# Experts of a routed FFN in two sweeps: all gates and ups, then all downs by column block, with the last projection between them

## What was changed

The last passes beyond 31 keep the old form: a loop does gate, up, down and combine of one pass at a time; with these inputs it runs once, for expert 31. Experts 0 to 30 go in two sweeps. The first does gate and up of all of them and keeps the 31 hidden windows in SBUF. The second goes through the four column blocks of 512; in each, eight loads ("tiles") bring the block's columns of the downs of four experts (three in the last). A tile's matmuls put four experts' rows under each other in one bank, one copy moves them out, and two matmuls per tile, for all four experts together, accumulate in PSUM over the block's eight tiles; VectorE then adds the block to the residual rows once. During blocks 1 to 3 the last projection is done for the previous block's 512 rows of `w_ple_gate`, in eight bites: its 1 MB loads are put between the tile loads, and VectorE sums the four blocks' products. Eight bites remain behind the last tile. GpSimd copies the residual rows at the start and does the last multiplication by `g_final`. The core of the diff:

```diff
@@ -38,10 +38,19 @@
...
 FAR = 1024.0
...
+GROUP = 4
+STAGES = D // 512
+PER_STAGE = EXPERTS // GROUP
+TILES_DOWN = STAGES * PER_STAGE
+IN_LAST = SWEPT - GROUP * (PER_STAGE - 1)
+PER_BLOCK = 8
+EARLY_BITES = (STAGES - 1) * PER_BLOCK
+BITES_IN_TILE = {2: (0,), 3: (1, 2), 4: (3,), 5: (4,), 6: (5, 6), 7: (7,)}
 assert LATER <= WIN
 
...
@@ -385,61 +420,77 @@
...
-            sp.dma_start(slot_d[:, lower], second_down[:, lower]).then_inc(d_in, 16)
+            sp.dma_start(slot_d[:, lower], third_up[:, lower]).then_inc(d_in, 16)
             sp.wait_ge(gate_done, 1)
-            sp.dma_start(slot_d[:, upper], second_down[:, upper]).then_inc(d_in, 16)
+            sp.dma_start(slot_d[:, upper], third_up[:, upper]).then_inc(d_in, 16)
             sp.wait_ge(up_done, 1)
-            load_gate(2, slot_e, e_in)
-            sp.wait_ge(gate_done, 2)
-            load_up(2, slot_b, b_in)
+            load_gate(3, slot_e, e_in)
             sp.wait_ge(up_done, 2)
-            load_down(2, slot_c, c_in)
+            load_up(3, slot_b, b_in)
+            for m in range(4, SWEPT):
+                slot, landed_in = ((slot_c, c_in), (slot_e, e_in))[m % 2]
+                sp.wait_ge(gate_done, m - 1)
+                load_gate(m, slot, landed_in)
+                slot, landed_in = ((slot_d, d_in), (slot_b, b_in))[m % 2]
+                sp.wait_ge(up_done, m - 1)
+                load_up(m, slot, landed_in)
+
             sp.wait_ge(s["tab_ready"], 1)
-            last = sp.value_load(tab[0:1, PASSES:PASSES + 1], min_val=EXPERTS - 1, max_val=MAX_PASSES - 1)
-
-            with sp.Fori(3, last) as n:
-                e = sp.value_load(tab[0:1, bass.ds(n, 1)], min_val=0, max_val=EXPERTS - 1)
-                sp.wait_ge(gate_done, n)
+            ended = sp.value_load(tab[0:1, PASSES:PASSES + 1], min_val=2, max_val=MAX_PASSES - EXPERTS + 2)
+            with sp.Fori(1, ended) as k:
+                e = sp.value_load(tab[0:1, bass.ds(k + (SWEPT - 1), 1)], min_val=0, max_val=EXPERTS - 1)
+                sp.wait_ge(gate_done, k + (SWEPT - 1))
                 load_gate(e, slot_e, e_in)
-                sp.wait_ge(up_done, n)
+                sp.wait_ge(up_done, k + (SWEPT - 1))
                 load_up(e, slot_b, b_in)
-                sp.wait_ge(down_done, n)
+                sp.wait_ge(gate_done, k + SWEPT)
                 load_down(e, slot_c, c_in)
...
+            def load_piece(i):
+
+                if i >= 2:
+                    sp.wait_ge(lo_ready, DENSE + 2 * (i - 2) + 2)
+                else:
+                    sp.wait_ge(up_done, SWEPT)
+                sp.dma_start(piece_ring[i % 2], ple_pieces[i]).then_inc(ple_in[i % 2], 16)
+
+            for n in range(TILES_DOWN):
+                if n == 0:
+                    sp.wait_ge(gate_done, ended + (SWEPT - 1))
+                elif n == 1:
+                    sp.wait_ge(up_done, ended + (SWEPT - 1))
+                else:
+                    sp.wait_ge(tile_done, max(n - 2, 1))
+                c, g = divmod(n, PER_STAGE)
+                slot = tile_slots[n % 3]
+                if n == TILES_DOWN - 1:
+                    for f in range(FC):
+                        w = slice(IN_LAST * 512 * f, IN_LAST * 512 * (f + 1))
+                        sp.dma_start(slot[:, w], last_down[c][:, w]).then_inc(piece_in[f], 16)
+                elif g == PER_STAGE - 1:
+                    sp.dma_start(slot[:, 0:IN_LAST * D], last_down[c]).then_inc(tile_in[n % 3], 16)
+                else:
+                    sp.dma_start(slot, tiles_down[(PER_STAGE - 1) * c + g]).then_inc(tile_in[n % 3], 16)
+                if c and g in (1, 2, 5, 6):
+                    load_piece(4 * (c - 1) + (1, 2, 5, 6).index(g))
+            sp.wait_ge(tile_done, TILES_DOWN - 2)
             for n in range(4):
-                w = slice(D * n, D * (n + 1))
-                sp.dma_start(slot_c[:, w], w_down[one(e)].rearrange("e p f -> (e p) f")[:, w]).then_inc(piece_in[n], 16)
...
+            for m in range(SWEPT):
+                if m == PROJECT_AT:
+                    for v in range(2, 8):
+                        projected_out(v)
+                sweep_pass(m)
+                if m % GROUP == GROUP - 1 or m == SWEPT - 1:
+                    turned_weights(m // GROUP)
             act.wait_ge(s["tab_ready"], 1)
-            last = act.value_load(tab[0:1, PASSES:PASSES + 1], min_val=EXPERTS - 1, max_val=MAX_PASSES - 1)
-            with act.Fori(2, PROJECT_AT) as m:
...
+            for n in range(TILES_DOWN):
+                c, g = divmod(n, PER_STAGE)
+                rows_out(n)
+                if c and g == 1:
+                    block_hi(c - 1)
+                    block_squares(c - 1)
+                for b in bites_at(n + 1):
+                    if b < EARLY_BITES:
+                        hi_piece(b)
 
             def gate(v):
 
...
@@ -1257,58 +1361,73 @@
...
+                loop_pair()
+                columns_of_next(m)
+                window(m + 1)
+                hidden(m, hid(SWEPT))
+                for v in range(8):
+                    loop_add(k, v)
+
+            def stage_add(c):
+
+                for t in range(TT):
+                    dve.wait_ge(s["combined"], 2 * PER_STAGE * (c + 1) - 1 + t)
+                    ys = y_t[t][:, 512 * c:512 * (c + 1)]
+                    tt(ys, ys, mid[:, 512 * t:512 * (t + 1)], ALU.add).then_inc(s["stage_added"], 1)
+
+            def z_part(c, n):
+
+                dve.wait_ge(bite_used, DENSE + PER_BLOCK * c + 2 * n + 2)
+                for t in range(TT):
+                    z, bank = x_t[t][:, 512 * n:512 * (n + 1)], product_bank(n, t)
+                    (tt(z, z, bank, ALU.add) if c else nc.vector.tensor_copy(z, bank)).then_inc(s["z_out"], 1)
...
+            def turn_block(c):
+
+                pe.wait_ge(s["stage_added"], 2 * c + 2)
+                if c:
+                    pe.wait_ge(s["z_out"], 8 * c)
+                for j in range(4):
                     for t in range(TT):
-                        ins = nc.tensor.transpose(turned_at(2, j)[:, P * t:P * (t + 1)],
...
@@ -1675,155 +1785,178 @@
...
+            def hidden_parts(m, gate, up, middle=None):
+
+                (w_g, gate_in, gate_landed), (w_u, up_in, up_landed) = gate, up
                 pe.wait_ge(s["win_ready"], m + 1)
-                pe.wait_ge(gate_in, landed_at[0])
-                half_hidden(acc[0], w_g, gate_half if begin else None).then_inc(gate_done, 1)
-                if not begin:
-                    for v in range(8):
-                        combine(m + (-1), v)
-                pe.wait_ge(up_in, landed_at[1])
-                if not begin:
+                pe.wait_ge(gate_in, gate_landed)
+                half_hidden(acc[0], w_g, middle).then_inc(gate_done, 1)
+                pe.wait_ge(up_in, up_landed)
+                if middle is None:
                     pe.wait_ge(s["hid_ready"], m)
                 half_hidden(acc[1], w_u).then_inc(up_done, 1)
-                turn_weights(m)
+
+            def folds(m):
+
                 dispatch(m + 1)
-                pe.wait_ge(s["selT_out"], m + 1)
                 pe.wait_ge(s["gu_out"], m * 2 + 1)
                 folded(0)
                 turn_window(m + 1)
                 pe.wait_ge(s["gu_out"], m * 2 + 2)
                 folded(1)
-                pe.wait_ge(down_in, landed_at[2])
-                pe.wait_ge(s["hid_ready"], m + 1)
-                if not begin:
...
+            for m in range(SWEPT):
+                if m == PROJECT_AT:
+                    pe.wait_ge(s["selT_out"], PROJECT_AT // GROUP)
+                    for v in range(2, 8):
+                        project(v)
+                    pe.wait_ge(s["proj_out"], 8)
+                if m == 1:
+                    pe.wait_ge(b_first_in, 32)
+                hidden_parts(m, gate_home(m), up_home(m), None if m else gate_half)
+                folds(m)
+                if m % GROUP == GROUP - 1 or m == SWEPT - 1:
+                    turn_weights(m // GROUP)
             pe.wait_ge(s["tab_ready"], 1)
-            last = pe.value_load(tab[0:1, PASSES:PASSES + 1], min_val=EXPERTS - 1, max_val=MAX_PASSES - 1)
...
+            def down(n):
+
+                members, w = in_group(n), tile_slots[n % 3]
+                if n == 0:
+                    pe.wait_ge(s["win_ready"], ended + SWEPT)
+                if n >= 2:
+                    pe.wait_ge(s["rows_out"], n - 1)
+                if n < TILES_DOWN - 1:
+                    pe.wait_ge(tile_in[n % 3], 16 * (n // 3 + 1))
+                for f in range(FC):
+                    if n == TILES_DOWN - 1:
+                        pe.wait_ge(piece_in[f], 16)
+                    for i in range(members):
+                        at = 512 * (members * f + i)
+                        ins = mm(acc[n % 2][WIN * i:WIN * (i + 1), :], hid(GROUP * (n % PER_STAGE) + i)[:, f, :],
+                                 w[:, at:at + 512], start=f == 0, stop=f == FC - 1)
```

(188 more changed lines are left out.)

507 lines of the change are left out of this document (227 added, 280 removed).

## The computation

```python
x = x + hier_moe(rmsnorm(x, norm_ffn_g), router_group, router_expert, w_exp_gate, w_exp_up, w_exp_down)
hp = rmsnorm(x, norm_ple_g)
x = x + jax.nn.sigmoid(hp @ w_ple_gate) * (p @ w_ple_proj)     # w_ple_gate: 2048 x 2048
return rmsnorm(x, norm_final_g)

# hier_moe: 32 experts, two per token, D = 2048, F = 512; for every expert e and its tokens xr
(jax.nn.silu(xr @ w_gate[e]) * (xr @ w_up[e])) @ w_down[e]     # gate, up: 2048 x 512; down: 512 x 2048
```

## The kernel as it stood

| what | before |
|---|---|
| time, median of 3 | 1750.98 us (1750.75 to 1753.53) |
| the profiled execution: time, span | 1754.53 us, 1752.7 us |
| mean granted clock of TensorE | 0.96 of full |
| busy share PE, DVE, ACT | 92%, 45%, 30% |
| read from HBM over the span | 556.24 MB, 319 GB/s |
| chain that ended last: PE, DMA | 60%, 36% of the span |

### Profiler output for the unedited kernel

One profiled execution on the slowest core, in us unless ns is written; L12 is line 12 of the kernel. 1 busy time (PEld: TensorE's weight loads), 2 busy tenths in 40 slices (PEclk: granted clock), 3 DMA queues, 4 the chain that ended last, 5 costly groups with the idle time before them and its releaser, 6 DMA issues.

```text
span 1752.7 us, 21357 instructions
## 1 busy us (share of the span) xinstructions
PE 1610.0 (92%) x8734; PEld 977.2 (56%) x8734; DVE 789.2 (45%) x1137; ACT 523.4 (30%) x753; POOL 7.6 (0%) x6
## 2 busy tenths in 40 slices
PE   8999999999999999999888888989888988888997
PEld 6888888888888888733333333333333332333486
DVE  5466676555554575453323333323333323332565
ACT  7543334445544344311110101011101011101364
POOL 0000000000010000000000000000000000000000
PEclk9999999999999999999998989889989889998999
DMA  9544435354455577699999999999999999999951
GB/s 386 212 149 163 169 145 192 144 192 179 158 217 214 191 278 313 266 391 406 431 432 431 432 433 433 432 431 418 431 432 432 431 431 431 431 434 432 378 192 63
DMA packets 28417, 559.06 MB, mean 319 GB/s; under 512 B 3280, under 2 KB 3664, under 8 KB 5584
## 3 DMA queue, kind: packets, MB, share of 16 engines
q1 hardware_dynamic: 28224, 558.31, 77.0%
q10 hardware_dynamic: 144, 0.04, 0.0%
HBM read 556.24 MB, written 2.10 MB: 319 GB/s over the span
## 4 chain that ended last, share of the span: by engine, by line
PE 60%; DMA 36%; ACT 1%; DVE 1%; issue 1%; SPq 0%; DVEq 0%; ACTq 0%
DMA arena<-in_w_gate 34%; PE acc L1448 12%; PE acc L1449 12%; PE acc L1450 12%; PE acc L1665 10%; PE big L1696 2%; PE big L1448 2%; PE big L1450 2%; PE big L1449 2%; PE big L1503 1%; DMA slot_b<-in_w_up 1%; PE big L1727 1%; PE big L1626 1%; DMA ring<-in_halves 1%; PE mid L1650 1%
## 5 line engine op out<-in xcount | busy, mean ns | idle before, releaser
L889 DVE TENSOR_TENSOR bite_lo<-ring,bite_hi 128x1024 fp32r<-128x1024 f32 x239 | 293.7, 1245 | 212.7 <-ACT bite_hi L507 212.1
L507 ACT ACTIVATE bite_hi<-ring 128x1024 fp32r<-128x1024 f32 x239 | 252.2, 1059 | 287.9 <-PE acc L1450 280.6
L1448 PE MATMUL acc<-bite_hi,hT_hi 128*128 128x512 f32 x832 | 328.4, 395 | 9.5 <-DVE bite_lo L876 6.4
L1449 PE MATMUL acc<-bite_hi,hT_lo 128*128 128x512 f32 x832 | 324.6, 390 | 0.0
L1450 PE MATMUL acc<-bite_lo,hT_hi 128*128 128x512 f32 x832 | 324.4, 390 | 0.0
L1278 DVE TENSOR_TENSOR ring<-ring,big 128x512 f32<-128x512 f32 x240 | 165.2, 688 | 250.3 <-PE big L1696 250.3
L1665 PE MATMUL acc<-arena,small 128*32 128x512 f32 x1024 | 152.5, 751 | 97.8 <-DMA arena<-in_w_gate 95.5
L1696 PE MATMUL big<-work,small 128*128 128x512 f32 x496 | 221.4, 599 | 0.7 <-ACT work L736 0.7
L1448 PEld LDWEIGHTS acc<-bite_hi,hT_hi 128*128 128x128 f32 x832 | 156.6, 188 | 45.3 <-issue 8.4
L1450 PEld LDWEIGHTS acc<-bite_lo,hT_hi 128*128 128x128 f32 x832 | 156.6, 188 | 33.0
L1449 PEld LDWEIGHTS acc<-bite_hi,hT_lo 128*128 128x128 f32 x832 | 156.7, 188 | 31.1
(11 more groups left out here) (297 smaller groups left out, 1429.6 us busy)
## 6 DMA issues: line engine op xcount, KB each, us to landing
arena<-in_w_gate SPq DMA_DIRECT2D x31, 4096.0 KB, 23.4
slot_b<-in_w_up SPq DMA_DIRECT2D x30, 4096.0 KB, 22.7
ring<-in_halves SPq DMA_DIRECT2D x59, 2048.0 KB, 7.8
hT_all<-in_w_down SPq DMA_DIRECT2D x29, 4096.0 KB, 22.8
arena<-in_halves SPq DMA_DIRECT2D x6, 2048.0 KB, 8.0
ring<-in_halves SPq DMA_DIRECT2D x4, 1024.0 KB, 17.7
xtok<-in_x SPq DMA_DIRECT2D x4, 1024.0 KB, 12.5
arena<-in_w_up SPq DMA_DIRECT2D x1, 4096.0 KB, 17.3
```

The costliest lines, as they stand in the source:

```text
L507: nc.scalar.activation(bite_hi[:, BITE * buf:BITE * (buf + 1)], src, ACT.Copy).then_inc(hi_ready, 1)
L889: tt(bite_lo[:, at], ring[g // PER_HALF % RING][:, quarter:quarter + BITE], bite_hi[:, at].bitcast(F32), ALU.subtract).then_inc(lo_ready, 1)
L1448: mm(dst, x_hi, y_hi, start=start, stop=False)
L1449: mm(dst, x_lo, y_hi, start=False, stop=False)
```

## A guess before measuring

Loads at 432 GB/s bound the experts, TensorE the end. Moving 66 us of matmuls for 29.1 us of loads nets 37; last tile at 1671 plus 7, 22, 11 and some 2 gives span 1713, predicted 1712 us, range 1702 to 1733.

## On the chip

The edit saved 1.0% of the run time.

| | before | after |
|---|---|---|
| time, median of 4 runs each | 1752.01 us (1750.75 to 1753.53) | 1733.56 us (1733.12 to 1737.75) |
| ratio, 95% interval | | 0.9896 (0.9883 to 0.9908) |
| the profiled execution: time, span | 1754.53, 1752.7 us | 1737.75, 1735.9 us |
| mean granted clock | 0.96 | 0.924 |

The change makes the kernel 18.5 us faster, 1.0%, where 39 were forecast; the time lies 0.6 us above the forecast range.

A forecast was written before the change was run, and what follows sets the result against it.

The forecast's parts named there:

- what the gain is: Last projection: 24 of 32 bites move under expert loads, 66 us leave the tail for 29.1 us of loads, 37 us net.
- The bill: Before the last tile lands: 12.6 MB of the last projection's weights loaded at full rate, 29.1 us more.
- room on TensorE: Both sweeps: TensorE fits under loads, about 13.2 against 19.4 us per expert in the first, 69 against 85 in the second.
- the rival: TensorE, idle twice per expert, runs at the lower clock: passes 22 instead of 19.4 us, 80 us more, 1792; slower 0.04.
- when the last tile is worked on: End of the second sweep: the last tile lands at 1671 us and its last matmuls follow.
- the size of the tail: Behind the last tile at 1671: 7 us for its work, 22 for eight bites, 11 to finish, some 2 for VectorE; 1713.
- the 9 us of before: Kernel before: the last projection's final matmul ends at 1743.7 us, 9 us before the end.
- some 2 us: In the tail: allowance for VectorE, which now also adds the block sums, some 2 us.

The follow-up runs named there:

- a new order alone: Changed kernel with VectorE summing unit v+1 before gating unit v, and ScalarE doing both last sigmoids before loading the square-root table: 1733.93 us.
- both edits: Changed kernel with the new order of the last units and without GpSimd's eight multiplications by g_final, output lacking that factor: 1727.99 us, ratio 0.9862.

## Review

### Why the forecast of 1712 us missed the measured 1733.6

**Right: what the gain is.** The forecast moved 24 of the last projection's 32 weight pieces (12 matmuls, 2.76 us each, 66 us in all) under the expert loads, and paid with 12.6 MB more to load at the full rate, 29 us. With the two sweeps kept but all those pieces put behind the last expert tile the kernel took 1786.6 us, slower than before the change. The main cause of the 18.5 us gain is therefore this overlap: 53 us between 1786.6 and 1733.6 us. Some 17 of them are waits, turns and slow matmuls at the block boundaries that the late place brings (83 us for 66 us of matmuls); an estimate without them is 1770 us, still slower than before. The two sweeps and the grouped combine (TensorE's combine work fell from 221 to 63 us) gain nothing by themselves, as loads at 430 GB/s set the pace there: with the late pieces the last load landed at 1642.8 us, before the change at 1642.4. They make room for the pieces. The bill came to 33.0 us where 29 were worked out, read from the start of the last down (the last tile's multiplication) in the kernels without and with early pieces (1644.4 and 1677.4 us); about 30 of it are the loads of the pieces.

**Right: room on TensorE, and the rival.** 13.2 us per expert in the first sweep were worked out against 19.4 of loads; measured are 71 of 100 us, 13.7 per expert, and two experts take 38.9 us (1075.4 to 1114.3 in the chain), 19.4 each. The second sweep was put at 69 of 85 us; it is 134.4 of 160 busy from 1460 to 1620, 71 of 85. The strongest way to slower, a lower clock from more idle time, did occur: in windows of 100 us in the first sweep the granted clock is 0.83 to 0.88 where it was 0.91 to 0.93, and the up matmuls of one slot, now behind a wait, average 823 ns, not 595. It cost no pace there, since slower matmuls only shortened waits for loads (133 us of waiting for ups are left). The Trainium skill, "TensorE: Matmul & The Clock Gate", section "Part 1: The HAM clock gate", has an idle array fall to 1.2 GHz, half of its full clock. The trace agrees: the 32 matmuls of a gate, up or down take 3.64 us behind work and, behind a wait for a load, 5.1 to 6.5 in all but a few cases (three of 23 in the chain took 3.7); one that took 6.49 us behind a wait of 3.9 ran at a granted clock of 0.53 in the first part of it (1665 to 1670 us).

**Wrong: when the last tile is worked on.** The forecast had the last down start at 1671 us, when its data land. It started at 1680.1 to 1681.2 us in three kernels that differ from the changed one only behind it, and at 1684.7 in the changed kernel's profiled execution. In the three the last of its data landed at 1674.5 to 1675.7 us, 3.5 to 4.7 later than worked out, and the down began about 5.5 us behind them. The loads of the pieces took some 30 us where 29 were worked out, and 1.5 to 2.6 us had been lost before the first piece was loaded, held against the kernel with late pieces; what brought these was not tested. The 5.5 us are TensorE's own work: the forecast checked its room as an average over a block (69 of 85 us) and not where the work stands. Three of the eight pieces are in the last two tiles, 8.3 us in front of the last down. With the pieces two each in tiles 2 to 5 the last down started at 1677.4 us, 0.9 behind its last data, and the kernel took 1729.1 us, 4.4 less.

**Wrong: the size of the tail.** From there to the end 42 us were forecast and 51.2 measured. The eight pieces took 22.1 us (22 forecast). Ahead of them, down, copy, combine, add, turn and split took 9.7 us and not 7. Behind them the forecast kept the 9 us of before and added 2 for sums and 2 for VectorE; 19.4 were measured. The last sigmoid starts 10.3 us behind the last matmul, where before it followed at once. Two causes, each in part hidden by the other, were shown together: the units (512 columns of half the tokens) are handed to and fro between VectorE and ScalarE (2.8 us per unit, and at the end ScalarE changes its function table between the two last sigmoids), and VectorE's instructions with both inputs in SBUF wait while GpSimd multiplies by g_final. In the traces the tail is 51.2 us with both, 50.9 with a new order alone (1733.9 us, nothing gained), 49.4 without GpSimd's multiplications alone (1731.4), and 45.3 with both edits (1728.0); the last two leave out the factor g_final. The step that failed here is the one that put VectorE's share at "some 2 us", with no term for its turns with ScalarE nor for its waits for GpSimd: the two are worth 5.9 us. The moving of the g_final product from VectorE to GpSimd, which the forecast did not price at all, saves VectorE 0.7 us a unit and costs as much in waiting once the order is tight.

Of the 21.6 us missed, about 10 (1681 less 1671) lie ahead of the last down, and 9.2 in the tail, 5.9 of which the new order without GpSimd's multiplications removed. The rest is between spans and times: the forecast set its time 1 us below its span of 1713, and 1681 + 51.2 gives a span of 1732.2 us, 1.4 under the measured time.

### What to carry to other kernels

Work hidden under a load-bound stretch is free only until the last load: check not just that it fits on average, but that none of it stands in front of the last load's consumer. When a long tail of matmuls is cut down, redo the account for the engines behind it; a chain of small steps that used to hide under 88 us of matmuls came out with 10 us. And a multiplication handed from VectorE to GpSimd can come back as waiting: here the 0.7 us that it saves VectorE in a unit was lost again once VectorE's work with two SBUF inputs stood close behind it. The kernel with that product back on VectorE was not run.

### What the hardware showed that was not expected

- VectorE and GpSimd: a 128x512 product with both inputs in SBUF takes 0.68 us alone and 1.38 to 1.79 us when issued while GpSimd's product runs (1.28 us alone); a split of 1024 columns 1.94 in place of 1.22 us; a sum with one input in PSUM 0.68 us either way. The final scaling of 2048 columns, with one tensor from SBUF, was held up too in the new order: 1.70 in place of 1.29 us. The Trainium skill, "SBUF — State Buffer", under "Who interferes with whom", says that a VectorE instruction with two SBUF inputs contends with a GpSimd instruction that reads SBUF, and one with at most one, outside the 2-port modes, does not. The trace agrees on the products, splits and sums: without GpSimd's eight products every gating product took 0.69 us again, and the splits 1.22 to 1.23. Whether the scaling ran in a 2-port mode no trace here shows.
- GpSimd loses as well: its first product, begun together with VectorE's 1.23 us split, took 2.37 us, the others 1.26 to 1.29. In the new order one that began 0.16 us behind a gating product of VectorE took 1.64 us, while that gating product kept its 0.68.
- One execution in four of the changed kernel ended 3.8 us later, and its trace shows the last 32-matmul down in front of the end at 6.49 us (granted clock 0.53 from 1665 to 1670 us) where other runs had 3.64, and 3.9 us of waiting in front of it, against 2.4 to 2.9. What made the difference was not tested.
